# A layer's input normalisation: the meta rows first and through ScalarE, two tiles normalised by VectorE

## The chip, the cores and the metric

The kernel runs on one core of a Trainium2 chip. The metric is the device time of one execution in microseconds (us). Three runs of the kernel before gave 787.22, 789.19 and 789.69 us, a median of 789.19 us. The profiled execution took 788.36 us; its span, from the first to the last instruction, is 785.8 us.

## What is computed

The program is one layer of a hybrid model in float32, on 512 tokens of width 1024 and 16 learned meta tokens in front of them. The change lies in its first step only:

```python
def _layer_norm(x, g, b, eps=1e-5):
    mu = xf.mean(-1, keepdims=True)
    var = jnp.mean(jnp.square(xf - mu), -1, keepdims=True)
    return (xf - mu) * lax.rsqrt(var + eps) * g + b

h = jnp.concatenate([meta_tokens, x], axis=1)     # 16 + 512 rows of 1024
h = _layer_norm(h, ln_in_g, ln_in_b)
p = h @ w_in                                       # then split into the branches' inputs
```

Behind it come an mLSTM branch, a sparse-attention branch, their gated sum, a second layer norm, a mixture of 16 experts and a last layer norm.

## The kernel before

The five engines run programs of their own, written out by hand, and wait for each other on counting semaphores. A product of float32 matrices is made as three products of a high part and a low part (`hi*hi + lo*hi + hi*lo`). So each 128x2048 unit of weights that arrives in `raw` is split: ScalarE copies it to `w_hi` (`split_hi`, L725), VectorE subtracts to get `w_lo` (`split_lo`, L1681).

The head of the program, up to the first product, runs like this:

- **Loads.** SyncE's queue issues the four 128x1024 tiles of `x` into `xn` (L412), then the 16 meta rows into `xm` (L413), the gain and bias columns `lng` and `lnb` (L414, L415), and then the large pieces of weight unit 0 (L422). ScalarE itself issues the three narrow pieces of unit 0 (L730, four columns each) after GpSimd has zeroed `raw` (`zero_done`). ScalarE's program is in order, so it does nothing else until the third of these is issued.
- **Statistics.** VectorE takes two `bn_stats` (L1695), one `bn_aggr` (L1696) and one addition (L1697) for each tile, and then for the meta rows. The addition raises `var_ready`. GpSimd raises the variance to the power -0.5 (L572, `rstd_ready`), one value for each row. Between the first tiles it also builds the masks `tri_qs` and `tri_st` (L575 to L580). VectorE makes the shift, minus mean times rstd (`shift_in`, L1688, `shift_ready`).
- **Normalising.** ScalarE applies scale and shift to each tile in place (L733, `xn_ready`); VectorE does the meta rows (L1701, `xm_ready`).
- **Turns.** TensorE transposes each tile in eight blocks of 128x128 (L1163); block `c` of every tile goes to bank `c`. Bank `c` is complete when the last tile's block `c` is turned (`xt_done`).
- **Split of the turned input.** ScalarE splits unit 0 (`split_hi(0)`), then takes the banks one by one, applies gain and bias and writes `hT_hi` (L744 to L751). VectorE runs `split_lo(0)` and then writes `hT_lo` for each bank (L1717), with the meta columns between banks 1 and 2 (L1708 to L1711). TensorE transposes the meta rows (L1169) into bank 0 once ScalarE has left it.
- **First products.** TensorE multiplies weight unit 0 with the 528 columns of `hT_hi` and `hT_lo` (`first_unit`, recorded at L1129 to L1131, 96 matmuls of 264 columns), bank by bank as `lo_x` counts up. ScalarE then empties the result (L755 and on).

The program behind it depends on these products, and its weight loads are released by the splits (`lo_ready`).

Of the kernel before, what the change touches and what calls it, by code (L numbers as in the profile page):

```python
# [85 lines left out]
def build(nc, a, onehot, router_const, entries, no_token, slot_numbers, out, h_dram, table_row, negm_row, table_dram, h1_dram, list_dram, y_dram, zero_rows):  # L86
    w_in = a["w_in"][0].rearrange("(c p) n -> p c n", p=P)
    with ExitStack() as ctx:
# [14 lines left out]
        def little(name, shape, dtype=F32):  # L103
# [179 lines left out]
            var_ready rstd_ready xn_ready xt_done hi_x lo_x affine_m xm_ready shift_ready h_ready h_stored  # L283
# [126 lines left out]
        def _(sp):  # L410
            for i in range(TT):
                sp.dma_start(xn[:, i, :], a["x"][0, i * P:(i + 1) * P, :]).then_inc(x_loaded[i], 16)  # L412
            sp.dma_start(xm[:, :], a["meta_tokens"]).then_inc(x_loaded[TT], 16)  # L413
# [135 lines left out]
        def _(pool):  # L549
# [19 lines left out]
            for i in range(TT + 1):  # L569
                n = P if i < TT else META  # L570
                pool.wait_ge(q["var_ready"], i + 1)
                nc.gpsimd.tensor_tensor(rstd[0:n, i:i + 1], mv[0:n, i, 1:2], mhalf[0:n, 0:1], ALU.pow).then_inc(q["rstd_ready"], 1)  # L572
                pool.wait_ge(q["rstd_ready"], i + 1)
                if i == 0:
                    step(nc.gpsimd.memset(tri_qs[:, :], 0.0))  # L575
                    step(nc.gpsimd.affine_select(out=tri_qs[:, :], in_=tri_qs[:, :], compare_op=ALU.is_ge, fill=NOT_CAUSAL,
                                                 base=0, pattern=[[-1, P]], channel_multiplier=1))
                elif i == 1:
                    step(nc.gpsimd.memset(tri_st[:, :], 0.0))
                    step(nc.gpsimd.affine_select(out=tri_st[:, :], in_=tri_st[:, :], compare_op=ALU.is_ge, fill=NEG_MASK,  # L580
                                                 base=0, pattern=[[1, P]], channel_multiplier=-1))

            step(nc.gpsimd.memset(mask[:, 0:P], 0.0))
# [134 lines left out]
        def _(act):  # L718
# [12 lines left out]
            for i in range(TT):  # L731
                act.wait_ge(q["shift_ready"], i + 1)
                nc.scalar.activation(xn[:, i, :], xn[:, i, :], ACT.Identity, bias=shift0[:, i:i + 1], scale=rstd[:, i:i + 1]).then_inc(q["xn_ready"], 1)  # L733
            act.wait_ge(q["load_consts"], 16 * 2)
# [380 lines left out]
        def _(pe):  # L1115
# [43 lines left out]
            pe.wait_ge(q["const_done"], 1)  # L1159
            for i in range(TT):  # L1160
                pe.wait_ge(q["xn_ready"], i + 1)
                for c in range(KC):
                    mm = nc.tensor.transpose(bank[c][:, i * P:(i + 1) * P], xn[:, i, c * P:(c + 1) * P], ident[:, :])  # L1163
                    if i == TT - 1:
                        mm.then_inc(q["xt_done"], 1)
# [507 lines left out]
        def _(dve):  # L1673
# [10 lines left out]
            tiles = [(xn[:, i, :], P) for i in range(TT)] + [(xm[:, :], META)]  # L1684
            def shift_in(i):

                dve.wait_ge(q["rstd_ready"], i + 1)
                v.tensor_scalar(shift0[:, i:i + 1], mv[:, i, 0:1], rstd[:, i:i + 1], -1.0, ALU.mult, ALU.mult).then_inc(q["shift_ready"], 1)  # L1688

            for i, (x, n) in enumerate(tiles):  # L1690
                if i == TT:
                    shift_in(TT - 1)
                dve.wait_ge(x_loaded[i], 16)
                for hh in range(2):
                    step(v.bn_stats(stats[0:n, i, hh, :], x[0:n, hh * 512:(hh + 1) * 512]))  # L1695
                step(v.bn_aggr(mv[0:n, i, :], stats[0:n, i, :, :].rearrange("p a b -> p (a b)")))  # L1696
                v.tensor_scalar(mv[0:n, i, 1:2], mv[0:n, i, 1:2], LN_EPS, None, ALU.add).then_inc(q["var_ready"], 1)  # L1697
                if 0 < i < TT:
                    shift_in(i - 1)
            dve.wait_ge(q["rstd_ready"], TT + 1)  # L1700
            v.tensor_scalar(xm[:, :], xm[:, :], mv[0:META, TT, 0:1], rstd[0:META, TT:TT + 1], ALU.subtract, ALU.mult).then_inc(q["xm_ready"], 1)  # L1701
# [570 lines left out]
```

## Time and profile before

| what | value |
|---|---|
| median of three runs | 789.19 us |
| the profiled execution | 788.36 us |
| its span | 785.8 us |
| TensorE busy (matmul) | 737.2 us, 94% |
| VectorE busy | 597.8 us, 76% |
| ScalarE busy | 431.8 us, 55% |
| GpSimd busy | 79.9 us, 10% |
| mean granted TensorE clock | 0.975 |

How to read it: an engine's busy time says little on what one stage is worth, since stages have different limits. The head is read from the chain of work that ended last and from the timelines of the engines between 0 and 36 us, with start times counted from the start of the span.

### The profile page before, as it was taken

How to read it: one execution, taken by the hardware profiler on the slowest of the kernel's cores; microseconds unless marked ns; L12 is line 12 of the kernel's file. 1: busy time of each engine (PE TensorE's matmuls, PEld its weight loads, DVE VectorE, ACT ScalarE, POOL GpSimd, SP SyncE). 2: the span in 40 equal slices, each digit the busy share in tenths (PEclk: the TensorE clock that was granted, in tenths of full speed). 3: DMA queues.
4: the chain of work that ended last, by engine and by line, in shares of the span. 5: the costliest groups of instructions: out<-in, count | busy, mean ns of one | idle time of the engine just before them, and what ended most of it. 6: DMA issues, size and time to landing. Idle time of an engine off the chain costs nothing.

```text
span 785.8 us, 10936 instructions
## 1 busy us (share of the span) xinstructions
PE 737.2 (94%) x4030; PEld 600.3 (76%) x4032; DVE 597.8 (76%) x832; ACT 431.8 (55%) x513; POOL 79.9 (10%) x113
## 2 busy tenths in 40 slices
PE   3899999999999999999999688999999999999993
PEld 3877999986777777878888466888888888888871
DVE  6967999796864445523766789898899899899878
ACT  4643242346555445742220514787778878878745
POOL 6010000000110000000001111111112111212001
PEclk9999999999999999999999868999999999999997
DMA  9675223410363111342179856999999999999162
GB/s 260 169 218 183 88 73 94 156 54 1 114 266 106 55 54 55 108 161 97 64 216 408 297 177 211 339 395 397 397 389 405 392 402 391 399 399 365 62 237 107
DMA packets 104702, 172.16 MB, mean 219 GB/s; under 512 B 20860, under 2 KB 41596, under 8 KB 104472
## 3 DMA queue, kind: packets, MB, share of 16 engines
q1 hardware_dynamic: 94784, 152.84, 54.6%
q0 software_dynamic: 4608, 12.92, 4.2%
q10 hardware_dynamic: 5272, 5.90, 2.4%
q8 instruction: 24, 0.39, 0.2%
q14 instruction: 14, 0.11, 0.0%
HBM read 161.32 MB, written 21.10 MB: 232 GB/s over the span
## 4 chain that ended last, share of the span: by engine, by line
PE 87%; DVE 8%; ACT 3%; issue 1%; ACTq 1%; POOL 0%; DVEq 0%; POOLq 0%
PE low L1129 17%; PE low L1130 16%; PE low L1131 16%; PE wide L1129 8%; PE wide L1131 8%; PE wide L1130 8%; PE wide L1532 2%; PE low L1411 1%; PE low L1371 1%; PE wide L1342 1%; PE wide L1545 1%; PE low L1539 1%; DVE m_lo L1983 1%; DVE slots L2081 1%; ACTq L730 1%
## 5 line engine op out<-in xcount | busy, mean ns | idle before, releaser
L1983 DVE TENSOR_TENSOR m_lo<-m_raw,m_hi 128x2048 fp32r<-128x2048 f32 x95 | 215.0, 2290 | 30.3 <-ACT m_hi L990 29.6
L990 ACT ACTIVATE m_hi<-m_raw 128x2048 fp32r<-128x2048 f32 x95 | 179.6, 1918 | 24.2 <-PE low L1131 23.8
L1129 PE MATMUL low<-m_hi,xe_hi 128*128 128x512 f32 x256 | 103.9, 406 | 1.0 <-DVE xe_lo L2059 0.6
L1131 PE MATMUL low<-m_hi,xe_lo 128*128 128x512 f32 x256 | 101.3, 396 | 0.0
L1130 PE MATMUL low<-m_lo,xe_hi 128*128 128x512 f32 x256 | 100.8, 394 | 0.0
L1129 PE MATMUL low<-hT_hi,w_hi 128*128 128x512 f32 (+1 forms) x240 | 94.6, 394 | 3.9 <-DVE hT_lo L1717 2.5
L1681 DVE TENSOR_TENSOR w_lo<-raw,w_hi 128x2048 fp32r<-128x2048 f32 x28 | 64.1, 2290 | 38.2 <-ACT w_hi L725 38.0
L1130 PE MATMUL low<-hT_lo,w_hi 128*128 128x512 f32 (+1 forms) x240 | 92.2, 384 | 0.0
L1131 PE MATMUL low<-hT_hi,w_lo 128*128 128x512 f32 (+1 forms) x240 | 91.6, 381 | 0.0
L725 ACT ACTIVATE w_hi<-raw 128x2048 fp32r<-128x2048 f32 x28 | 53.5, 1909 | 16.5 <-PE wide L1131 8.3
L1129 PEld LDWEIGHTS low<-m_hi,xe_hi 128*128 128x128 f32 x256 | 48.8, 190 | 13.7 <-DVE m_lo L1983 3.0
L1131 PEld LDWEIGHTS low<-m_hi,xe_lo 128*128 128x128 f32 x256 | 48.6, 190 | 10.8
L1129 PEld LDWEIGHTS low<-hT_hi,w_hi 128*128 128x128 f32 x240 | 45.9, 191 | 13.7 <-issue 3.0
L1130 PEld LDWEIGHTS low<-m_lo,xe_hi 128*128 128x128 f32 x256 | 49.0, 191 | 9.4
L1129 PE MATMUL wide<-m_hi,hd_hi 128*128 128x512 f32 x128 | 51.5, 402 | 1.4 <-DVE hd_lo L2068 1.4
L1131 PEld LDWEIGHTS low<-hT_hi,w_lo 128*128 128x128 f32 x240 | 45.9, 191 | 8.9
L1130 PEld LDWEIGHTS low<-hT_lo,w_hi 128*128 128x128 f32 x240 | 45.9, 191 | 8.2 <-issue 0.2
L1131 PE MATMUL wide<-m_hi,hd_lo 128*128 128x512 f32 x128 | 50.1, 392 | 0.0
L1130 PE MATMUL wide<-m_lo,hd_hi 128*128 128x512 f32 x128 | 49.8, 389 | 0.0
L1129 PE MATMUL wide<-hT_hi,w_hi 128*128 128x264 f32 x128 | 36.9, 288 | 1.1 <-ACT relu L806 1.0
L1130 PE MATMUL wide<-hT_lo,w_hi 128*128 128x264 f32 x128 | 36.3, 284 | 0.0
L1131 PE MATMUL wide<-hT_hi,w_lo 128*128 128x264 f32 x128 | 36.3, 283 | 0.0
(402 smaller groups left out, 1408.6 us busy)
## 6 DMA issues: line engine op xcount, KB each, us to landing
m_raw<-in_w_gate SPq DMA_DIRECT2D x32, 1024.0 KB, 8.7
m_raw<-in_w_up SPq DMA_DIRECT2D x32, 1024.0 KB, 8.2
m_raw<-in_w_down SPq DMA_DIRECT2D x31, 1024.0 KB, 9.1
raw<-in_w_in SPq DMA_DIRECT2D x19, 1024.0 KB, 5.2
raw<-in_w_out SPq DMA_DIRECT2D x4, 1024.0 KB, 5.1
y<-y_dram SPq DMA_DIRECT2D x8, 512.0 KB, 6.6
table_dram<-table_row ACTq DMA_DIRECT2D x1, 2624.0 KB
strips<-table_dram SPq DMA_DIRECT2D x8, 264.0 KB, 4.2
```

The source lines that it names most:

```text
L725: nc.scalar.activation(w_hi[:, u % SPL, :], raw[:, u % RAW, :], ACT.Copy).then_inc(q["hi_ready"], 1)
L730: act.dma_start(unit3(raw, 0, 0)[:, :, to:to + n], src).then_inc(raw_loaded[0], 16)
L990: nc.scalar.activation(m_hi[n % MS][:, :], (m_spare if is_last(n, j) else m_raw[slot])[:, :], ACT.Copy).then_inc(q["m_hi_ready"], 1)
L1129: nc.tensor.matmul(outp, lh, rh, start=first, stop=False)
L1130: nc.tensor.matmul(outp, lh, rl, start=False, stop=False)
L1131: return nc.tensor.matmul(outp, ll, rh, start=False, stop=last)
L1342: nc.tensor.matmul(o, qaT[lo:lo + 64, pair, qb * P:(qb + 1) * P], khT[lo:lo + 64, pair, 0:META + nr], start=True, stop=False)
L1371: mm = nc.tensor.transpose(bank[1 + i % 2][:, j * P:(j + 1) * P], prob[:, 4 * (n % 2) + i, META + j * P:META + (j + 1) * P], ident[:, :])
L1411: mm = nc.tensor.matmul(place(i), v_h[:, j, h * AD:(h + 1) * AD], pT[:, j, i, :], start=False, stop=(j == qb))
L1532: mm = nc.tensor.transpose(wide[1][:, c * P:(c + 1) * P], xg[slot][:, c * P:(c + 1) * P], ident[:, :])
L1681: v.tensor_tensor(w_lo[:, u % SPL, :], raw[:, u % RAW, :], w_hi[:, u % SPL, :].bitcast(F32), ALU.subtract).then_inc(q["lo_ready"], 1)
L1983: v.tensor_tensor(m_lo[n % MS][:, :], (m_spare if is_last(n, j) else m_raw[n % MR])[:, :], m_hi[n % MS][:, :].bitcast(F32), ALU.subtract). ...
```

## The change

The meta rows are loaded first. Their statistics move from VectorE to ScalarE: a copy that sums, a scaling to minus the mean, a square that sums, and a scaling that gives the variance (`meta_var`). GpSimd takes the power for the meta rows right behind tile 0, so it waits for `meta_var` there. ScalarE normalises tile 0, then the meta rows, then tile 1, and goes on to `split_hi(0)`. VectorE normalises tiles 2 and 3 itself, without a shift. TensorE runs 16 products of the identity with itself, into a part of bank 7 that is overwritten later, before it waits for tile 0.

```diff
         @block.sync
+            sp.dma_start(xm[:, :], a["meta_tokens"]).then_inc(x_loaded[TT], 16)
             for i in range(TT):
                 sp.dma_start(xn[:, i, :], a["x"][0, i * P:(i + 1) * P, :]).then_inc(x_loaded[i], 16)
-            sp.dma_start(xm[:, :], a["meta_tokens"]).then_inc(x_loaded[TT], 16)
...
         @block.gpsimd
-            for i in range(TT + 1):
-                n = P if i < TT else META
+            for i in range(TT):
                 pool.wait_ge(q["var_ready"], i + 1)
-                nc.gpsimd.tensor_tensor(rstd[0:n, i:i + 1], mv[0:n, i, 1:2], mhalf[0:n, 0:1], ALU.pow).then_inc(q["rstd_ready"], 1)
-                pool.wait_ge(q["rstd_ready"], i + 1)
+                nc.gpsimd.tensor_tensor(rstd[:, i:i + 1], mv[:, i, 1:2], mhalf[:, 0:1], ALU.pow).then_inc(q["rstd_ready"], 1)
+                pool.wait_ge(q["rstd_ready"], i + 1 if i == 0 else i + 2)
+                if i == 0:
+                    pool.wait_ge(q["meta_var"], 1)
+                    nc.gpsimd.tensor_tensor(rstd[0:META, TT:TT + 1], mv[0:META, TT, 1:2], mhalf[0:META, 0:1], ALU.pow).then_inc(q["rstd_ready"], 1)
+                    pool.wait_ge(q["rstd_ready"], 2)
...
+            pool.sem_inc(q["var_ready"], 1)
...
         @block.scalar
-            for i in range(TT):
+            meta = lambda t: t[0:META, 0:1]
+            spare = tmpT[0:META, :, :].rearrange("p a b -> p (a b)")
+            act.wait_ge(x_loaded[TT], 16)
+            step(nc.scalar.activation(spare, xm[:, :], ACT.Copy, accum_out=meta(total2)))
+            step(nc.scalar.activation(meta(negmu2), meta(total2), ACT.Copy, scale=-1.0 / D))
+            step(nc.scalar.activation(spare, xm[:, :], ACT.Square, bias=meta(negmu2), accum_out=meta(spread2)))
+            nc.scalar.activation(mv[0:META, TT, 1:2], meta(spread2), ACT.Copy, scale=1.0 / D, bias=LN_EPS).then_inc(q["meta_var"], 1)
+            for i in range(2):
                 act.wait_ge(q["shift_ready"], i + 1)
                 nc.scalar.activation(xn[:, i, :], xn[:, i, :], ACT.Identity, bias=shift0[:, i:i + 1], scale=rstd[:, i:i + 1]).then_inc(q["xn_ready"], 1)
+                if i == 0:
+                    act.wait_ge(q["rstd_ready"], 2)
+                    step(nc.scalar.activation(meta(var2), meta(negmu2), ACT.Copy, scale=rstd[0:META, TT:TT + 1]))
+                    nc.scalar.activation(xm[:, :], xm[:, :], ACT.Identity, bias=meta(var2), scale=rstd[0:META, TT:TT + 1]).then_inc(q["xm_ready"], 1)
...
         @block.tensor
+            for _ in range(16):
+                nc.tensor.matmul(bank[7][:, (TT - 1) * P:TT * P], ident[:, :], ident[:, :], start=True, stop=True)
             for i in range(TT):
-                pe.wait_ge(q["xn_ready"], i + 1)
+                pe.wait_ge(q["xn_ready"] if i < 2 else q["shift_ready"], i + 1)
...
         @block.vector
             def shift_in(i):
-                dve.wait_ge(q["rstd_ready"], i + 1)
+                dve.wait_ge(q["rstd_ready"], i + 1 if i == 0 else i + 2)
                 v.tensor_scalar(shift0[:, i:i + 1], mv[:, i, 0:1], rstd[:, i:i + 1], -1.0, ALU.mult, ALU.mult).then_inc(q["shift_ready"], 1)
-            for i, (x, n) in enumerate(tiles):
-                if i == TT:
-                    shift_in(TT - 1)
+            for i in range(TT):
...
-                if 0 < i < TT:
+                if 0 < i < 3:
                     shift_in(i - 1)
-            dve.wait_ge(q["rstd_ready"], TT + 1)
-            v.tensor_scalar(xm[:, :], xm[:, :], mv[0:META, TT, 0:1], rstd[0:META, TT:TT + 1], ALU.subtract, ALU.mult).then_inc(q["xm_ready"], 1)
+            for i in range(2, TT):
+                dve.wait_ge(q["rstd_ready"], i + 2)
+                v.tensor_scalar(xn[:, i, :], xn[:, i, :], mv[:, i, 0:1], rstd[:, i:i + 1], ALU.subtract, ALU.mult).then_inc(q["shift_ready"], 1)
```

## Rows read from the trace of the kernel before

**Rows 1.** The page: the last chain's shares of the span by engine.

```profile
PE 87%; DVE 8%; ACT 3%; issue 1%; ACTq 1%; POOL 0%; DVEq 0%; POOLq 0%
```

**Rows 2.** The chain that ended last, by time: start us, us, what.

```profile
3.17 0.68 ACTq L730
...
3.88 4.82 ACTq L730
...
10.03 4.47 ACT xn L733 x4
...
14.57 1.91 ACT w_hi L725
...
16.57 2.29 DVE w_lo L1681
...
22.19 0.59 PE low L1129
...
34.19 0.61 ACT kidx L755
```

**Rows 3.** Timeline, SyncE's queue: start us, us, queue line operation out<-in xcount.

```profile
0.81 1.82 SPq L412 DMA_DIRECT2D xn<-in_x  x4
2.67 0.60 SPq L413 DMA_DIRECT2D xm<-in_meta_tokens  x1
```

**Rows 4.** DMA queues, 7.0 to 7.5 us: packets, MB, share of 16 engines.

```profile
q1 hardware_dynamic: 50, 0.20, 99.5%
q10 hardware_dynamic: 49, 0.00, 5.5%
```

**Rows 5.** Timeline, ScalarE, last layer norm: first and last instruction of one tile's statistics.

```profile
766.68 1.06 ACT L1109 ACTIVATE y<-h 128x1024 f32<-128x1024 f32 x1 [3.27 <-DVE h L2215]
...
769.37 0.20 ACT L1112 ACTIVATE var<-spread 128x1 f32<-128x1 f32 x1
```

**Rows 6.** Timeline, VectorE, 4 to 16 us.

```profile
4.29 1.42 DVE L1695 BATCH_NORM_STATS2 stats<-xn 128x6 f32<-128x512 f32 x2 [4.29 <-DMA xn<-in_x]
...
5.99 0.15 DVE L1697 TENSOR_SCALAR mv<-mv 128x1 f32<-128x1 f32 x1
...
12.40 0.21 DVE L1688 TENSOR_SCALAR shift<-mv,rstd 128x1 f32<-128x1 f32 x1 [0.60 <-POOL rstd L572]
12.53 1.39 DVE L1695 BATCH_NORM_STATS2 stats<-xm 16x6 f32<-16x512 f32 x2
...
15.04 0.80 DVE L1701 TENSOR_SCALAR xm<-xm,mv,rstd 16x1024 f32<-16x1024 f32 x1 [0.72 <-POOL rstd L572]
```

**Rows 7.** Timeline, GpSimd, 6 to 19 us.

```profile
6.30 0.56 POOL L572 TENSOR_TENSOR rstd<-mv,mhalf 128x1 f32<-128x1 f32 x1 [0.72 <-DVE mv L1697]
...
7.27 0.29 POOL L576 TENSOR_SCALAR_AFFINE_SELECT tri_qs<-tri_qs 128x128 f32<-128x128 f32 x1
...
15.42 0.58 POOL L584 TENSOR_SCALAR_AFFINE_SELECT mask<-mask 128x128 bf16<-128x128 bf16 x1
...
16.64 2.30 POOL L588 TENSOR_TENSOR fold<-fold,ident 128x16 f32<-128x16 f32 x1
```

**Rows 8.** Timeline, TensorE, 11 to 49 us.

```profile
11.41 1.08 PE L1163 MATMUL low<-ident,xn 128*128 128x128 f32 x4 [11.41 <-ACT xn L733]
...
15.51 0.60 PE L1163 MATMUL wide<-ident,xn 128*128 128x128 f32 x4
...
17.93 0.64 PE L1169 MATMUL low<-ident,xm 16*128 16x16 f32 x8 [0.95 <-ACT hT_hi L751]
...
47.99 1.02 PE L1224 MATMUL wide<-oneh,relb 32*8 32x512 f32 x2
```

**Rows 9.** Timeline, ScalarE, 16 to 18 us: the second step on bank 0.

```profile
17.16 0.63 ACT L751 ACTIVATE hT_hi<-tmpT 128x512 fp32r<-128x512 f32 x1
```

**Rows 10.** Busy time by stretch: PE, PEld, DVE, ACT, POOL, PEclk, DMA share, GB/s.

```profile
24.00:25.00 1.00, 1.00 (x7) 1.00 (x7) 0.88 (x3) 0.94 (x2) 0.00 (x0) 0.50 0.40 8
...
28.00:34.00 6.00, 6.00 (x52) 6.00 (x51) 5.67 (x6) 1.00 (x1) 0.00 (x0) 1.00 0.86 303
```

More of the change, by code:

```diff
@@ L282, in build @@
             load_consts load_late
-            var_ready rstd_ready xn_ready xt_done hi_x lo_x affine_m xm_ready shift_ready h_ready h_stored
+            var_ready rstd_ready xn_ready xt_done hi_x lo_x affine_m xm_ready meta_var shift_ready h_ready h_stored
             hi_ready lo_ready
@@ L1681, in split_lo @@
                 v.tensor_tensor(w_lo[:, u % SPL, :], raw[:, u % RAW, :], w_hi[:, u % SPL, :].bitcast(F32), ALU.subtract).then_inc(q["lo_ready"], 1)
-            tiles = [(xn[:, i, :], P) for i in range(TT)] + [(xm[:, :], META)]
             def shift_in(i):
-                dve.wait_ge(q["rstd_ready"], i + 1)
+                dve.wait_ge(q["rstd_ready"], i + 1 if i == 0 else i + 2)
                 v.tensor_scalar(shift0[:, i:i + 1], mv[:, i, 0:1], rstd[:, i:i + 1], -1.0, ALU.mult, ALU.mult).then_inc(q["shift_ready"], 1)
-            for i, (x, n) in enumerate(tiles):
-                if i == TT:
-                    shift_in(TT - 1)
+            for i in range(TT):
                 dve.wait_ge(x_loaded[i], 16)
                 for hh in range(2):
-                    step(v.bn_stats(stats[0:n, i, hh, :], x[0:n, hh * 512:(hh + 1) * 512]))
-                step(v.bn_aggr(mv[0:n, i, :], stats[0:n, i, :, :].rearrange("p a b -> p (a b)")))
-                v.tensor_scalar(mv[0:n, i, 1:2], mv[0:n, i, 1:2], LN_EPS, None, ALU.add).then_inc(q["var_ready"], 1)
-                if 0 < i < TT:
+                    step(v.bn_stats(stats[:, i, hh, :], xn[:, i, hh * 512:(hh + 1) * 512]))
+                step(v.bn_aggr(mv[:, i, :], stats[:, i, :, :].rearrange("p a b -> p (a b)")))
+                v.tensor_scalar(mv[:, i, 1:2], mv[:, i, 1:2], LN_EPS, None, ALU.add).then_inc(q["var_ready"], 1)
+                if 0 < i < 3:
                     shift_in(i - 1)
-            dve.wait_ge(q["rstd_ready"], TT + 1)
-            v.tensor_scalar(xm[:, :], xm[:, :], mv[0:META, TT, 0:1], rstd[0:META, TT:TT + 1], ALU.subtract, ALU.mult).then_inc(q["xm_ready"], 1)
+            for i in range(2, TT):
+                dve.wait_ge(q["rstd_ready"], i + 2)
+                v.tensor_scalar(xn[:, i, :], xn[:, i, :], mv[:, i, 0:1], rstd[:, i:i + 1], ALU.subtract, ALU.mult).then_inc(q["shift_ready"], 1)
             wide_c = lambda t: t[:, :].rearrange("p (c o) -> p c o", o=1).to_broadcast([P, KC, META])
```

## The prediction

> **What bounds the kernel now.** I read the page first: the chain of work that ended last lies to 87% on TensorE, with 8% on VectorE, 3% on ScalarE, and no share for a data transfer [rows 1]. So what comes first in time hands its delay on: a head that is longer by some microseconds makes the whole longer by as much, unless a wait for something that doesn't come out of the head stands in between. The chain shows none.
>
> Then I read that chain in order of time for the head [rows 2]. The reader is to see that it begins neither on VectorE nor with the input tiles. It begins with ScalarE's own third DMA issue, which holds the engine from 3.88 to 8.70 us. Tile 0 follows at 10.03 us (a table load lies between), four tiles in 4.47 us, the split of unit 0 (1.91 us from 14.57), and VectorE's `w_lo`, which starts at 16.57 us. TensorE's products start in earnest at 22.19 us, and ScalarE takes their result at 34.19 us. The start of `w_lo` is the number that I follow: VectorE's low parts of the banks are queued behind it, and TensorE waits for these.
>
> **ScalarE's start.** The change puts ScalarE's new work behind that same third issue, and nothing in it makes the issue shorter. Why it is long: between 7.0 and 7.5 us the queue of SyncE moved 50 packets of 4 KB each and ScalarE's queue 49 of 16 bytes [rows 4], one for one, so ScalarE's thousands of small packets can only run down once the input tiles are through. In the new order the meta rows stand ahead of the tiles. An issue of a tile takes 1.82/4 = 0.45 us and the meta rows' one took 0.60 [rows 3], so the tiles come 0.45 to 0.6 us later. ScalarE is then free between 8.70 us (if the end of the issue doesn't move) and 9.3; I take 9.15, since what the small packets wait for is the end of the tiles. The table load must still come first: from the issue's end to tile 0 it was 10.03 - 8.70 = 1.33 us [rows 2], so the first new instruction starts at 10.45 to 10.5; I go on with 10.45.
>
> **Statistics of the meta rows on ScalarE.** The last layer norm runs the same four operations on a tile; from the start of the copy to the end of the variance it took 769.37 + 0.20 - 766.68 = 2.89 us [rows 5]. That row has 128 partitions and the new one 16; two `bn_stats` took 1.42 us on 128 partitions and 1.39 on 16 [rows 6], so I count it in full. `meta_var` comes at 13.34, and tile 0 starts at 13.25 (instructions overlap by about 0.1: four tiles of 1.23 take 4.6 us). Before, it started at 10.03. This is the main cost: 2.9 us ahead of everything on an engine that already began the chain. What is taken from ScalarE (tiles 2 and 3, 2.3 us) lies behind it.
>
> **The new waits.** GpSimd waits for `meta_var` right after tile 0, and behind that wait are queued the powers of tiles 1, 2 and 3. Its steps: 0.16 us to react (6.30 against VectorE's end at 6.14), 0.56 for the power, 14.06; the mask `tri_qs`, from 6.86 to 7.56 in the old order, 0.70; the power of tile 1, done by 15.38 [rows 6, 7]. VectorE has had nothing to do since tile 2: its `shift_in(1)` stands ahead of the statistics of tile 3. Left alone it would be done with these early: tile 0 lands at 4.29 + 0.45, each tile's statistics take 5.99 + 0.15 - 4.29 = 1.85 us [rows 6], so tile 3 would be through near 12.2. Now the shift runs from 15.41 and tile 3's statistics from 15.55, and its variance is there at 17.40. ScalarE meanwhile: tile 0 to 14.48; a 0.2 us scaling and the meta rows' normalisation (I take the 1.23 us of a tile) to 15.85; tile 1 from 15.75 to 16.95; the split of unit 0 from 16.85 to 18.75.
>
> **VectorE's two tiles.** A tensor-scalar over 1024 elements of a row took 0.80 us [rows 6]. Tile 2 runs from 17.30 to 18.10. The power of tile 3 is asked for at 17.55. If nothing disturbs it, it is done at 18.11, tile 3 is normalised by 18.94, and `w_lo` starts at 18.86, as the overlap goes. But the trace shows GpSimd slowed beside VectorE: a select of 0.29 us took 0.58 when it began at 15.42, with VectorE's 0.80 us instruction running to 15.84, and a `fold` addition of 128x16 elements took 2.30 us, from 16.64 to 18.94, with `w_lo` running to 18.86 [rows 6, 7, 2]. Both ended 0.1 to 0.2 us behind VectorE. So the power ends between 18.2 (0.1 behind tile 2) and 18.66 (0.56 behind it), and `w_lo` starts between 18.95 and 19.4. I take 19.1, nearer the rows. The reason that the Trainium skill gives (SBUF — State Buffer, Who interferes with whom) is that VectorE in its two-port mode and GpSimd share one port pair, which the first comer holds for its whole instruction. By that rule alone the power can't start before 18.10 and the whole 0.56 us follows, the late end of my bracket; by no such rule the sum would be 0.25 us less than I take. Those rows side with the rule, and only the size is open.
>
> **The sum.** `w_lo` starts at 19.1 instead of 16.57: +2.5 us. ScalarE's split, done at 18.75, isn't what comes last any more. From there VectorE and ScalarE do the same work as before. Removed from VectorE: 1.79 us of meta statistics, 0.80 of meta rows and two shifts, against two tiles of 0.80 added; with the waits ahead of it none of this is seen.
>
> **The turns and the idle products.** A float32 product of 512 columns took about 0.86 us at the full clock (two records, 1.02 to the end of the second) [rows 8], so one of 128 columns takes 0.21 there and 0.43 at half. The 16 products start at 5.6 us and take 3.4 to 6.8; they are over by 12.4 at the latest, while tile 0 is only ready at 14.5. They cost nothing, and by that gap they also help little. Before, four turns took 1.08 us at 11.41, and 0.60 at 15.51, ends included, so a tile of eight takes about 1.7 us at the slow pace and 0.9 at the fast one [rows 8]. Now they come in pieces: tile 0 at 14.5 for 1.7 us at the slow pace, tile 1 from 17.0 to 18.7, tile 2 then, tile 3 from 19.3 to 19.6 on. If they are fast by tile 2, bank 0 is complete at 19.9 and ScalarE's two steps on it (16.4 to 17.79 before, 1.4 us [rows 2, 9]) are done by 21.3, before `w_lo` ends at 21.4. If they stay slow, bank 0 comes at 20.8, the first low part waits until 22.2, and that costs 0.7 us. In the first products the clock was at 0.50 in 24 to 25 us and at 1.00 from 28 us on [rows 10], that is, 1.2 and 2.4 GHz; before its fall TensorE had been idle for some 2.5 us after the meta rows' turns, which ended at 18.57 [rows 8]. The new idle stretch there is shorter by about 0.8 us. If the clock is kept, the 3.4 us of matmuls from 22.19 at half the clock would run in 1.7, but TensorE would wait for low parts that VectorE makes at some 1.2 us a bank; of the 1.7 us I estimate that 0.5 would be left. I count nothing for it.
>
> **Against the runs.** The profiled execution of 788.36 us becomes 790.9. It lies 0.83 us under the median of the runs, so the forecast for a median is 789.19 + 2.5 = 791.7.
>
> **The rivals.**
> - *As summed*: +2.5, with ScalarE free at 8.7 to 9.3 and the power's bracket from +1.9 to +3.0. Chance 0.58.
> - *The turns are late too*: they stay slow up to tile 3 and the power takes its late end. +2.5 + 0.3 + 0.7 = +3.5, 792.7. For it speaks that TensorE idles before tile 0 and before tile 1; against it, that before it ran fast by its third tile [rows 8]. Chance 0.12.
> - *The clock stays up in the first products*: +2.0, 791.2. Chance 0.10.
> - *Faster: ScalarE's third issue no longer stalls.* In the new order ScalarE's first issue meets one tile fewer ahead of it (SyncE is at tile 3 by 2.64 us, where it was at the meta rows). If the third then took 0.68 us as the second did [rows 2], ScalarE would be free at 4.6, the meta statistics would be done by 8.75, tile 1 by 12.4, the split by 14.2, and VectorE, with `shift_in(1)` at 10.8, would start `w_lo` at 14.5: 2.1 us less, 787.1. This is what the change needs to pay; it decides from a release of ScalarE before 9.15 - 2.5 = 6.6 us on. Against it stands the one-for-one exchange of packets [rows 4], by which the small packets can't be through before the tiles are. Chance 0.11.
> - *It isn't handed on*: something later takes up the delay, and the time is 789.2. The chain shows no such wait. Chance 0.09.
>
> **How the numbers follow.** The likeliest case gives 791.7. Noise of the medians, by the spread of the three runs, is about 1 us to either side. The case of the stall removed lies below the range, and the range takes in the others but for their tails: 789.0 to 793.2. A measurement of this kernel can tell about 0.3%, 2.4 us, from no change, and the forecast lies on that line. Slower by more than that: half of the first case and a bit, most of the second, a little of the third, 0.47. Within it: the other half of the first, most of the third, the last, and half of the faster one, 0.45. Faster: 0.08.
>
> **What would show it.** In the profile after: ScalarE's third issue ends at 8.7 to 9.3 us; its first sum over the meta rows starts near 10.45; GpSimd's second power waits until about 13.5; VectorE idles 5 us ahead of the shift of tile 1; `w_lo` starts near 19.1; ScalarE takes the first result near 36.7; and the rest of the timeline is that of before, 2.5 us later. A third issue that ends before 6.6 us would refute the forecast, and so would statistics of the meta rows that run before it. A start of `w_lo` near 19 with an unchanged total would put the error in the handing on.

## The result and the profile after

| what | before | after |
|---|---|---|
| median of 12 runs | 788.17 us (786.09 to 790.71) | 791.02 us (789.61 to 792.65) |
| ratio, 95% interval | | 1.0033 (1.0021 to 1.0045) |
| profiled execution, its span | 788.36, 785.8 us | 791.33, 789.6 us |

The kernel became slower by 0.33%, some 2.6 us by the ratio and 2.85 by the medians. The three runs of before that stood ahead of the prediction had a median of 789.19 us; the twelve of the table, these three among them, have 788.17.

The chain that ended last, by time, in the kernel after (start us, us, what), to be held against [rows 2]:

```profile
3.92 5.03 ACTq L734
8.98 1.28 ACT L738
10.27 1.16 ACT tmpT L738 x2
...
13.16 1.13 ACT xn L744
...
15.66 1.23 ACT xn L744
16.94 1.12 PE low L1180 x4
...
20.86 0.79 ACT tmpT L764
...
22.34 0.69 DVE hT_lo L1732
...
37.61 0.61 ACT kidx L770
```

ScalarE's third DMA issue still begins the chain and ends at 8.95 us (8.70 before). The meta rows' statistics stand behind it, from 10.27 to 13.16 us, on the engine that was already last. From 16.94 us on the chain runs through TensorE's turns, which it had not touched before, and no longer through `w_lo`. The first result leaves the banks at 37.61 us instead of 34.19: +3.42 us.

VectorE of the kernel after, timeline (start us, us, engine, line, operation, out<-in, xcount, and in brackets the idle time and its releaser), the head and three later instructions:

```profile
15.23 0.21 DVE L1704 TENSOR_SCALAR shift<-mv,rstd 128x1 f32<-128x1 f32 x1 [5.01 <-POOL rstd L571]
...
17.12 0.80 DVE L1716 TENSOR_SCALAR xn<-xn,mv,rstd 128x1024 f32<-128x1024 f32 x1
18.37 0.87 DVE L1716 TENSOR_SCALAR xn<-xn,mv,rstd 128x1024 f32<-128x1024 f32 x1 [0.44 <-POOL rstd L571]
19.16 2.37 DVE L1698 TENSOR_TENSOR w_lo<-raw,w_hi 128x2048 fp32r<-128x2048 f32 x1
22.34 0.69 DVE L1732 TENSOR_TENSOR hT_lo<-tmpT,hT_hi 128x512 fp32r<-128x512 f32 x1 [0.81 <-ACT hT_hi L766]
...
102.90 2.28 DVE L1698 TENSOR_TENSOR w_lo<-raw,w_hi 128x2048 fp32r<-128x2048 f32 x1
...
445.73 1.29 DVE L2027 SCALAR_TENSOR_TENSOR h<-h,mv,g 128x1024 f32<-128x1024 f32 x1 [0.93 <-PE wide L1478]
...
749.90 2.29 DVE L1998 TENSOR_TENSOR m_lo<-m_raw,m_hi 128x2048 fp32r<-128x2048 f32 x1
```

VectorE's first low part and the same three late instructions in the kernel before, its timeline:

```profile
18.78 0.70 DVE L1717 TENSOR_TENSOR hT_lo<-tmpT,hT_hi 128x512 fp32r<-128x512 f32 x1
...
99.48 2.28 DVE L1681 TENSOR_TENSOR w_lo<-raw,w_hi 128x2048 fp32r<-128x2048 f32 x1
...
442.31 1.28 DVE L2012 SCALAR_TENSOR_TENSOR h<-h,mv,g 128x1024 f32<-128x1024 f32 x1 [0.93 <-PE wide L1461]
...
747.70 2.29 DVE L1983 TENSOR_TENSOR m_lo<-m_raw,m_hi 128x2048 fp32r<-128x2048 f32 x1
```

The first low part starts 3.56 us later than before (22.34 against 18.78). From the first result on the delay is handed on without loss: +3.42 us there, +3.42 at 99.48 and +3.42 at 442.31. At 747.70 it is 2.20, and the spans differ by 3.8. In between the granted clock differs. Busy time by stretch (span, PE, PEld, DVE, ACT, POOL, PEclk, DMA share, GB/s), before and then after:

```profile
446.00:452.00 6.00, 0.12 (x4) 0.13 (x5) 5.15 (x25) 5.02 (x3) 0.00 (x0) 0.50 0.83 277
...
760.00:762.00 2.00, 2.00 (x10) 1.66 (x9) 1.06 (x2) 0.69 (x1) 0.00 (x0) 1.00 1.03 422
```

```profile
446.00:452.00 6.00, 1.77 (x36) 1.10 (x28) 5.02 (x17) 4.46 (x7) 0.00 (x0) 1.00 0.99 335
...
760.00:762.00 2.00, 2.00 (x6) 1.52 (x6) 2.00 (x2) 0.00 (x0) 0.00 (x0) 0.50 1.02 412
```

The profile of before had the low level from 446 us and the one after only from 452; near 760 us it is the other way round. Such falls differ from execution to execution (more below), so two single profiles can be off by over a microsecond against each other. Only the medians speak of the total; the profiles speak of the head.

TensorE of the kernel after, timeline, 5 to 22 us:

```profile
5.64 6.71 PE L1176 MATMUL wide<-ident 128*128 128x128 f32 x32 [5.64 <-POOL ident_b L566]
14.35 0.65 PE L1180 MATMUL low<-ident,xn 128*128 128x128 f32 x4 [2.00 <-ACT xn L744]
...
16.94 1.12 PE L1180 MATMUL low<-ident,xn 128*128 128x128 f32 x4 [1.31 <-ACT xn L744]
...
20.40 1.06 PE L1180 MATMUL low<-ident,xn 128*128 128x128 f32 x4
```

The idle products run down at 12.35 us. Tile 0's turns are fast (0.65 us for the first four), and from tile 1 on all of them are slow (1.06 to 1.12), where [rows 8] had 0.60 by the third tile. The granted clock was 1.00 from 14 to 15 us and 0.50 from 16 to 21 us. Bank 0 is complete only at 20.86 us, so VectorE, done with `w_lo` at 21.5, waits 0.81 us.

### The profile page after: what moved, and what is told of

Read it like the earlier page. It is cut to its first block, busy times and chain, and to the rows that moved or that the text cites. A ratio compares the mean times of both kernels' runs of the same rounds, so it can differ in the third digit from the quotient of the medians.

```text
span 789.6 us, 11003 instructions
## 1 busy us (share of the span) xinstructions
PE 742.3 (94%) x4064; PEld 604.7 (77%) x4064; DVE 596.8 (76%) x827; ACT 433.3 (55%) x519; POOL 80.1 (10%) x113
## 4 chain that ended last, share of the span: by engine, by line
PE 87%; DVE 8%; ACT 3%; issue 1%; ACTq 1%; POOL 0%; DVEq 0%; POOLq 0%
PE low L1144 17%; PE low L1145 17%; PE low L1146 17%; PE wide L1144 8%; PE wide L1145 8%; PE wide L1146 8%; PE wide L1549 2%; DVE slots L2096 1%; DVE m_lo L1998 1%; PE low L1428 1%; PE low L1388 1%; PE wide L1359 1%; PE low L1556 1%; ACTq L734 1%; PE wide L1366 1%
```

## Experiments

Each kernel ran beside the kernel before on the same chip, in twelve runs unless said otherwise. The expectations were on record before the runs. The four comparisons had medians of before of 788.15, 788.05, 788.72 and 788.47 us.

### What in the change costs the time

**Without the idle products** (`no_idle`).

```diff
-            for _ in range(16):
-                nc.tensor.matmul(bank[7][:, (TT - 1) * P:TT * P], ident[:, :], ident[:, :], start=True, stop=True)
```

> The changed kernel without the 16 idle products. In the changed kernel's profile they end at 12.35 us, the turns begin fast at 14.35, fall to the slow pace by tile 1 and stay slow to 22.3; ScalarE then waits 2.2 us for bank 0. Theory A (the products raise the clock too early, and it falls in the middle of the turns): without them the turns start slow at 14.35, are fast by tile 2 or 3 as in the kernel before (some 4 us after their start), bank 0 is complete near 19.7 instead of 20.8, the first low part starts near 21.5 instead of 22.3, and ScalarE takes the first result near 36.8 instead of 37.6: 0.8 us less. Theory B (the products do no harm; the turns are slow because they come in pieces): first result at 37.6, no change. Rival C (they help, since tile 0 is turned fast): first result later than 37.6. VectorE's w_lo should start at 19.16 in every case.

790.34 us, ratio 1.0026 (1.001 to 1.0043). TensorE's timeline, 14 to 22 us:

```profile
14.74 1.09 PE L1178 MATMUL low<-ident,xn 128*128 128x128 f32 x4 [14.74 <-ACT xn L744]
...
17.24 1.12 PE L1178 MATMUL low<-ident,xn 128*128 128x128 f32 x4 [0.56 <-ACT xn L744]
...
20.06 0.60 PE L1178 MATMUL low<-ident,xn 128*128 128x128 f32 x4
```

Without the products the turns begin slow and end fast; with them it is the other way round. The granted clock (the last column but two) didn't fall here, not even where four turns took 1.09 us:

```profile
14.00:21.00 7.00, 5.70 (x32) 5.19 (x32) 4.91 (x8) 5.58 (x6) 5.23 (x11) 1.00 1.03 305
```

Bank 0 is taken at 20.37 us, although ScalarE's issue had ended 0.31 us later here (9.26), and the first low part starts at 21.85 instead of 22.34, right behind `w_lo` (19.47 us, 2.37 us long), so the turns hold up nothing any more. The first result comes at 36.38 us instead of 37.61. Only 0.49 of these 1.23 us are the turns. The rest is the first products: in this profile the clock stayed at 1.00 during them, and in that of the changed kernel it was 0.50 from 26 to 28 us. So the products don't help, and in the one profile of each kernel the turns end later with them. In the medians the difference is 0.7 us, with intervals that overlap: the total doesn't settle it.

**The third narrow piece issued by SyncE** (`third_on_sp`): the stall in ScalarE's issue is gone, the rest of the change stands. By the order of the pieces in `units[0]`, SyncE issues it between the large piece of 256 KB and that of 512 KB, not behind both, so it also puts a load of small packets ahead of the last large one.

```diff
-                    if u or n > MH:
+                    if u or n > MH or to == 96:
...
-                if n <= MH:
+                if n <= MH and to != 96:
```

> The changed kernel with one edit: the third narrow piece of weight unit 0 is issued by SyncE's queue behind the large pieces, so ScalarE issues two instead of three. Theory (ScalarE's third issue, 3.9 to 8.95 us, holds the new statistics back): ScalarE is free at 3.9, the table load ends at 5.2, the meta variance is ready near 8.1 instead of 13.2, GpSimd's powers and VectorE's tile 3 follow without the 5 us wait, and w_lo starts near 14.3 instead of 19.16; the first result comes near 32 instead of 37.6, some 2 us before that of the kernel before (34.19), and the total is about 2 us under the kernel before (786). Rival (the statistics cost what they cost, wherever the issue ends, and the piece that is moved arrives too late): w_hi waits for the weights near 16 to 17 us, w_lo starts at 17 to 18, and the total lies within 1.5 us of the kernel before.

788.97 us, ratio 1.0006 (0.999 to 1.0022). ScalarE's timeline, 1 to 17 us:

```profile
2.64 1.40 ACTq L734 DMA_DIRECT2D raw<-in_w_in  x2
...
15.01 1.91 ACT L729 ACTIVATE w_hi<-raw 128x2048 fp32r<-128x2048 f32 x1 [2.41 <-DMA raw<-in_w_in]
```

ScalarE is free at 4.04 us, and the loss against before is gone from the medians: what the change costs, it costs because it stands behind the stalled issue. Nothing is gained either. ScalarE has both tiles done by 12.6 us and then waits 2.41 us for weight unit 0. `w_lo` starts at 17.03, and the expectation of 14.3 is refuted; the rival, by which the split waits for the weights, came true with a wait that ended at 15.01. What landed last wasn't the moved piece (issued at 9.90 us, 3.4 us to landing) but the 512 KB piece behind it, at 10.76 + 4.2 = 14.96 us (SyncE's timeline, then the view of its DMA issues: KB each, median us from issue to landing):

```profile
10.76 0.66 SPq L422 DMA_DIRECT2D raw<-in_w_in  x1
```

```profile
raw<-in_w_in SPq DMA_DIRECT2D x1, 512.0 KB, 4.2
```

There is a second limit behind the one that was removed: **the landing of unit 0**. It can be read in the kernel before as well, where nobody waits for it. The same two views have the last large piece there:

```profile
8.76 1.29 SPq L422 DMA_DIRECT2D raw<-in_w_in  x1
```

```profile
raw<-in_w_in SPq DMA_DIRECT2D x1, 512.0 KB, 5.7
```

It landed at 8.76 + 5.7 = 14.46 us, 0.1 us ahead of the split at 14.57 [rows 2].

**GpSimd's meta power last, the meta rows behind tile 1** (`power_last`): the statistics stay on ScalarE, VectorE's 5 us wait goes.

```diff
-                if i == 0:
-                    pool.wait_ge(q["meta_var"], 1)
-                    nc.gpsimd.tensor_tensor(rstd[0:META, TT:TT + 1], ...)
...
+            pool.wait_ge(q["meta_var"], 1)
+            nc.gpsimd.tensor_tensor(rstd[0:META, TT:TT + 1], ...)
...
-                if i == 0:
-                    act.wait_ge(q["rstd_ready"], 2)
+                if i == 1:
+                    act.wait_ge(q["rstd_ready"], TT + 1)
```

> The changed kernel with GpSimd's power for the meta rows behind those of the four tiles, and ScalarE's normalising of the meta rows behind tile 1; nothing else. It takes VectorE's 5.0 us wait ahead of tile 1's shift away and leaves ScalarE's 2.9 us of statistics ahead of tile 0. If the statistics on ScalarE are the whole cost and the wait behind GpSimd only fills time: VectorE normalises tiles 2 and 3 by 13.9, ScalarE splits unit 0 at 16.8 as now, w_lo starts at about 18.6 instead of 19.16 (behind w_hi), the turns are complete earlier so that ScalarE doesn't wait for bank 0, and the first result is near 36.3 instead of 37.6. If the wait on GpSimd were the main cost, w_lo would start near 16.6 and the first result come near 34.2, as before the change. If the turns alone were late, w_lo stays near 19.2 and the result comes near 36.8.

789.93 us, ratio 1.0026 (1.0009 to 1.0043). VectorE's timeline, 12 to 22 us:

```profile
13.51 0.81 DVE L1715 TENSOR_SCALAR xn<-xn,mv,rstd 128x1024 f32<-128x1024 f32 x1 [0.44 <-POOL rstd L571]
19.04 2.29 DVE L1697 TENSOR_TENSOR w_lo<-raw,w_hi 128x2048 fp32r<-128x2048 f32 x1 [4.71 <-ACT w_hi L728]
21.25 0.68 DVE L1731 TENSOR_TENSOR hT_lo<-tmpT,hT_hi 128x512 fp32r<-128x512 f32 x1
```

Tiles 2 and 3 are done by 14.3 us instead of 19.2, and `w_lo` starts only 0.12 us earlier: its wait has another name now, ScalarE's split at 17.03 us. The queue behind GpSimd filled time that ScalarE's statistics would have cost anyway. The statistics' 2.9 us are the price; the 5 us idle time is not. Bank 0 is taken at 19.06 us without a wait for the turns, although the 16 products stand ahead of them as in the changed kernel. TensorE's timeline:

```profile
14.59 1.12 PE L1179 MATMUL low<-ident,xn 128*128 128x128 f32 x4 [2.65 <-ACT xn L743]
...
18.75 0.60 PE L1179 MATMUL low<-ident,xn 128*128 128x128 f32 x4
```

Here the granted clock was 0.50 from 15 to 17 us and 1.00 again from 18: the same products, and the last turns are fast.

**Statistics of the meta rows back on VectorE, as its first work** (`meta_dve`): GpSimd takes their power first, ScalarE normalises tiles 0 and 1, splits, and takes the meta rows behind the split.

```diff
-            step(nc.scalar.activation(spare, xm[:, :], ACT.Copy, accum_out=meta(total2)))
...
+            dve.wait_ge(x_loaded[TT], 16)
+            for hh in range(2):
+                step(v.bn_stats(stats[0:META, TT, hh, :], xm[:, hh * 512:(hh + 1) * 512]))
```

> The changed kernel with the statistics of the meta rows back on VectorE, but as its first work, in the time in which it waits for tile 0; ScalarE does tile 0, tile 1, the split of unit 0, and then the meta rows. The meta rows are loaded first, VectorE does tiles 2 and 3, and the idle products stay. Theory (what costs is ScalarE's statistics behind its third issue, not the moved load nor VectorE's two tiles): ScalarE starts tile 0 at 10.3, splits unit 0 from 12.6 to 14.5, VectorE ends the meta statistics near 5.0 and tile 3 near 14.0, w_lo starts at 14.5 instead of 19.16 (before the change: 16.57), the first result comes near 32.5, and the total is 1.5 to 2 us under the kernel before (786 to 786.5). Rival (the moved load or VectorE's share of the tiles costs by itself): w_lo at 16.5 or later, total at or over the kernel before.

788.50 us, ratio 1.0006 (0.9992 to 1.002). VectorE works on the meta rows from 2.88 to 4.7 us, when no tile has landed yet. ScalarE's tiles are done by 13.2 us, and again the split waits for the weights, from ScalarE's timeline:

```profile
10.80 2.39 ACT L736 ACTIVATE xn<-xn,shift,rstd 128x1024 f32<-128x1024 f32 x2
14.69 1.91 ACT L727 ACTIVATE w_hi<-raw 128x2048 fp32r<-128x2048 f32 x1 [1.51 <-DMA raw<-in_w_in]
```

`w_lo` starts at 16.71 us, not at 14.5 as expected. The two cures, a released ScalarE and statistics elsewhere, end at the same floor and at the same ratio.

### The floor: what the landing of unit 0 depends on

**The kernel before with the meta load first** (`load_first_only`): SyncE's load of `xm` moved ahead of the tiles, nothing else.

> The kernel before with one edit: SyncE loads the meta rows ahead of the four tiles. Theory (the moved load delays ScalarE's third issue by a part of the 0.45 us that the tiles come later, and no more): the issue ends between 8.7 and 9.2 us instead of 8.70, w_lo starts at 16.6 to 17.1 instead of 16.57, and the total is 0 to 0.5 us over the kernel before. Rival (the load order is a large part of the loss): w_lo at 18 or later and the total 1.5 us or more over.

788.22 us, ratio 1.0001 (0.9986 to 1.0016). The issue ends at 9.24 us and `w_lo` starts at 17.18, 0.6 later than before, where the prediction had counted 0.45 us for the moved load. In the total it can't be seen: the interval reaches from 1.1 us less to 1.3 us more.

**The kernel before with the third piece on SyncE** (`third_on_sp_before`): the edit of `third_on_sp` alone.

> The kernel before with one edit: the third narrow piece of weight unit 0 is issued by SyncE behind the large pieces. In the changed kernel this edit freed ScalarE at 4.07 us and brought w_lo no further than 17.03, since the split waited until 15.01 us for the weights themselves. Theory (the landing of unit 0 is a floor of the head, whoever normalises): ScalarE is through with tile 3 near 13.8, then waits for the weights until 14.6 to 15.1, w_lo starts at 16.6 to 17.1, and the total is that of the kernel before, within 1 us. Rival (ScalarE's third issue is what bounds the head of the kernel before): w_lo at 15.7, total 0.9 us less.

789.06 us, ratio 1.001 (0.9997 to 1.0023). ScalarE is free at 3.82 us, its four tiles are done by 14.7, and it still waits:

```profile
15.15 1.91 ACT L725 ACTIVATE w_hi<-raw 128x2048 fp32r<-128x2048 f32 x1 [0.46 <-DMA raw<-in_w_in]
```

Taking the stall away alone gained nothing before the change: the 512 KB piece, again issued behind the moved narrow one, lands at 11.00 + 4.1 = 15.10 us. What the stall costs with the landing left where it was isn't shown by this run, as its edit moves both.

**Columns behind both weight units** (`weights_first`): `meta_dve`, with the loads of `lng` and `lnb` (4 KB each) moved behind units 0 and 1, and the waits for them behind the splits.

```diff
-            sp.dma_start(lng[:, :], ...)
-            sp.dma_start(lnb[:, :], ...)
...
             load(0)
             load(1)
+            sp.dma_start(lng[:, :], ...)
+            sp.dma_start(lnb[:, :], ...)
...
-            dve.wait_ge(q["load_consts"], 16 * 2)
             split_lo(0)
+            dve.wait_ge(q["load_consts"], 16 * 2)
```

> The kernel with the meta statistics as VectorE's first work (where the split waited for the weights to 14.69 us and w_lo started at 16.71), with the gain and bias columns, 1024 packets of 4 bytes each, loaded behind weight units 0 and 1 instead of ahead of them, and the waits for them behind the splits of unit 0. Theory (unit 0 lands late because small packets stand ahead of it): ScalarE splits unit 0 right behind tile 1 at 12.9 to 13.2, w_lo starts near 15.0, the meta rows' normalisation is through by 16.2, bank 0 is taken near 16.2, and the first low part starts near 17.6 instead of 19.1; total 1 to 1.5 us under the kernel before. Rival (the landing is set by something else): the split still waits to 14 us or later, total as that kernel, 0 to 0.5 us over the kernel before.

788.92 us, ratio 1.0011 (0.9999 to 1.0023). The split waits 2.50 us for the weights and starts at 15.50 us. The 512 KB piece did come earlier: SyncE issued it at 3.64 us, and with 9.0 us to landing it was there at 12.64. What came last was ScalarE's third narrow piece, at 3.82 + 11.7 = 15.52 us, by ScalarE's timeline and the view of the DMA issues:

```profile
3.82 5.48 ACTq L732 DMA_DIRECT2D raw<-in_w_in  x1
```

```profile
raw<-in_w_in ACTq DMA_DIRECT2D x1, 16.0 KB, 11.7
```

With the columns out of the way the large pieces are early, and the narrow piece on ScalarE's queue takes their place as the last to land.

**Both together** (`combined`): `weights_first` with the third piece on SyncE, and the meta rows normalised ahead of the split.

> All that paid or might pay: the meta statistics as VectorE's first work, the third narrow piece issued by SyncE, gain and bias columns behind the weights, ScalarE normalises tile 0, tile 1 and the meta rows and then splits unit 0. Theory: ScalarE is free at 4.1, tile 0 runs from 8.1 to 9.3, tile 1 to 10.5 or behind its shift, the meta rows to 12, the split starts at 12 to 13, w_lo starts when VectorE has normalised tile 3, near 14.3, and the first low part near 16.6 instead of 18.78: total 1.5 to 2.2 us under the kernel before. Rival (the weights still land near 14.5): w_lo at 16.5, total equal to the kernel before within 0.5 us.

788.86 us, ratio 1.0006 (0.9993 to 1.0019). ScalarE's timeline, 13 to 19 us:

```profile
13.39 1.91 ACT L727 ACTIVATE w_hi<-raw 128x2048 fp32r<-128x2048 f32 x1 [0.37 <-DMA raw<-in_w_in]
17.69 0.78 ACT L752 ACTIVATE tmpT<-low,lnb,lng 128x512 f32<-128x512 f32 x1 [2.39 <-DMA lnb<-in_ln_in_b]
```

The floor has moved: the split starts 1.2 us earlier than in [rows 2]. But the columns now come last, and bank 0 waits 2.39 us for `lnb`. One wait has taken the other's place.

**Columns between units 0 and 1** (`columns_next`): `combined`, with both column loads ahead of `load(1)`.

```diff
             load(0)
+            sp.dma_start(lng[:, :], ...)
+            sp.dma_start(lnb[:, :], ...)
             load(1)
-            sp.dma_start(lng[:, :], ...)
-            sp.dma_start(lnb[:, :], ...)
```

> The combined kernel with one edit: the gain and bias columns are loaded behind weight unit 0 and ahead of unit 1. In the combined kernel w_lo started at 15.33 us, 1.2 us before that of the kernel before, but bank 0 couldn't be taken until the bias column had landed at 17.69. Theory (the columns are the last floor of the head, and unit 1, first needed near 27 us, can give way): the columns land by 15.5 to 16, ScalarE takes bank 0 between 15.4 and 16.2, the first low part starts near 17.6 (18.78 before), the first result comes near 33.5 to 34, and the total is 0.5 to 1.2 us under the kernel before. Rival (another load or the clock takes it back): first low part at 18.5 or later, total equal to the kernel before or above it.

786.03 us in 6 runs, ratio 0.996 (0.9947 to 0.9973): faster than both kernels. ScalarE's timeline, 13 to 17 us:

```profile
13.45 1.92 ACT L727 ACTIVATE w_hi<-raw 128x2048 fp32r<-128x2048 f32 x1 [0.34 <-DMA raw<-in_w_in]
15.27 0.77 ACT L752 ACTIVATE tmpT<-low,lnb,lng 128x512 f32<-128x512 f32 x1
```

and VectorE's:

```profile
15.39 2.29 DVE L1686 TENSOR_TENSOR w_lo<-raw,w_hi 128x2048 fp32r<-128x2048 f32 x1 [0.96 <-ACT w_hi L727]
17.60 0.71 DVE L1728 TENSOR_TENSOR hT_lo<-tmpT,hT_hi 128x512 fp32r<-128x512 f32 x1
```

Neither the weights nor the columns hold up anything for long, and the first low part starts at 17.60 us, 1.18 before the 18.78 of the kernel before. The first result comes at 33.62 us, 0.57 before. The median's gain is larger than the head explains: 3.2 us by the ratio (2.1 to 4.2 by its interval), against 0.5 to 1.2 expected. Where the rest comes from isn't shown.

**The same without the idle products** (`columns_no_idle`).

> The same kernel without the 16 idle products. They run from 5.6 to 11.4-12 us and tile 0 is ready at 9.7, so they delay its turns, but bank 0 is complete only after tile 3, near 14.7. Theory (products ahead of the turns neither help nor harm where the turns don't set the end): same first low part within 0.2 us, total within 0.5 us of the kernel with them. Rival (without them the turns are slow to the end): bank 0 is complete 0.3 to 0.9 us later and ScalarE takes it later.

786.38 us, ratio 0.9969 (0.9956 to 0.9982), the same within the intervals, and the first low part starts at 17.50 us. No effect of the products can be seen here.

**The loads' order alone** (`loads_only`): the kernel before with the third piece on SyncE, the columns behind unit 0 and the waits behind the splits. ScalarE normalises all four tiles as before.

> The kernel before with only the load edits of the faster kernel: the third narrow piece issued by SyncE, gain and bias columns behind unit 0 and ahead of unit 1, the waits for them behind the splits of unit 0. The meta rows are loaded and treated as in the kernel before, ScalarE normalises all four tiles, no idle products. It tells whether the gain of that kernel (ratio 0.996) is the loads' alone. Theory (both are needed: with the weights there by 13.4 us, ScalarE's four tiles are the next bound): the third and fourth tile run from 12.3 to 14.7 behind their shifts, the split of unit 0 from 14.6, w_lo starts at 16.5, the first low part at 18.8, as in the kernel before, and the total is within 0.7 us of it. Rival (the loads alone bring it): w_lo at 15.4, first low part at 17.6, total 1.5 us or more under the kernel before.

787.13 us, ratio 0.9985 (0.997 to 1.0), a gain that isn't clear of noise. The weights no longer hold up the split, which runs at 14.26 us right behind tile 3; `w_lo` starts at 16.19 and the first low part at 18.40. In the profiles' heads the loads' order brings 0.38 us of the 1.18 at the first low part, and by the ratios about 1.2 of 3.2 us, with intervals that touch. The rest came with the other edits of `columns_next` together: VectorE takes tiles 2 and 3 from ScalarE and the meta rows' statistics first. They weren't measured apart. In the profiles the two halves need each other: with the tiles shared and the weights landing at 14.6 us or later (`meta_dve`, `third_on_sp`), `w_lo` started at 16.71 and 17.03 us, and the median didn't fall.

### The turns' clock

**Products up to the turns and between them** (`turns_filled`): 23 products ahead instead of 16, and 7 between the turns of tiles 0 and 1.

```diff
-            for _ in range(16):
+            for _ in range(23):
...
+                if i == 0:
+                    for _ in range(7):
+                        nc.tensor.matmul(bank[7][:, (TT - 1) * P:TT * P], ident[:, :], ident[:, :], start=True, stop=True)
```

> The changed kernel with 23 idle products ahead of the turns and 7 more between the turns of tile 0 and tile 1, so that TensorE is hardly idle from 5.6 us to the end of the turns. In the changed kernel the turns of tiles 1 to 3 ran at the slow pace and bank 0 was taken at 20.86 us. Theory (the pace fell because TensorE was idle before and between the turns): all turns run fast, bank 0 is taken at 19.6 to 19.9, the first low part starts near 21.5 instead of 22.34, the first result near 36.7 instead of 37.61, and the total is 0.5 to 0.9 us under the changed kernel, still 1.5 to 2 us over the kernel before. Rival (the pace doesn't depend on the gaps): bank 0 at 20.8 and the total as the changed kernel.

789.72 us, ratio 1.0013 (1.0002 to 1.0025). TensorE's timeline, 5 to 24 us:

```profile
5.64 7.03 PE L1176 MATMUL wide<-ident 128*128 128x128 f32 x46 [5.64 <-POOL ident_b L566]
14.48 0.66 PE L1180 MATMUL low<-ident,xn 128*128 128x128 f32 x4 [1.82 <-ACT xn L744]
...
15.41 1.73 PE L1185 MATMUL wide<-ident 128*128 128x128 f32 x14
...
19.43 0.66 PE L1180 MATMUL low<-ident,xn 128*128 128x128 f32 x4 [0.22 <-DVE xn L1719]
```

All turns are fast now. Bank 0 is taken at 19.80 us instead of 20.86, and the first low part starts at 21.59 instead of 22.34, right behind `w_lo`. But the first result comes at 37.64 us, where 36.7 was expected and the changed kernel had 37.61: in this profile the clock was at the low level from 23 us on, and the first products, which start at 23.86 us, ran at it until 29.5. By the ratios, (1.0033 - 1.0013) x 788, the kernel is some 1.6 us faster than the changed one, more than the 0.5 to 0.9 expected, but the two intervals still touch and the profile shows no gain behind the head. So with the gaps filled the turns stayed fast in this profile; a gain in the total isn't shown. Products between the meta rows' turns and the first products weren't tried, since no bank is free there.

## Why the prediction came out as it did

- **The start of ScalarE.** Taken as 9.15 us for the end of the issue, within 8.7 to 9.3; measured 8.95 in this execution. In six other executions with the meta load first and the same three pieces on ScalarE it was 9.08 to 9.47, so 9.15 is a fair middle. Tile 0 had landed at 4.73, as counted (4.74). The rival by which the stall goes away didn't happen.
- **Statistics and new waits.** The statistics took 2.89 us, as the row of the last layer norm said, although 16 partitions and not 128 were at work. VectorE's wait ahead of the shift was 5.01 us (5 predicted), tile 3's variance came at 17.20 (17.40) and the power of tile 3 ended 0.41 us behind VectorE's instruction, inside the bracket of 0.1 to 0.56. `w_lo` started at 19.16 us (19.1). This hit is in part luck: everything up to the last power ran 0.2 us ahead of the sum, since the issue ended at 8.95 and not 9.15, and the power took some 0.2 us longer than the sum's middle. By the Trainium skill (SBUF — State Buffer, Who interferes with whom) the second comer is blocked for the whole of the first one's instruction; that alone would have put the end of the power at 17.92 + 0.56 = 18.48 us. It was at 18.33. The trace sides with the blocking, but the wait was shorter than the rule gives by 0.15 us. Of the two rows that the prediction argued from, the `fold` one ran beside `w_lo`, a subtraction of two tensors and no tensor-scalar, so only the first is the same case as here.
- **What is late next.** This step failed in the profile: the sum took the turns as "fast by tile 2", bank 0 in time at 19.9 us, and nothing for their lateness. They were slow from tile 1 to tile 3, bank 0 came at 20.86, and 0.81 us of waiting were added ahead of the first low part. That is the rival with a chance of 0.12, in its first half; the power's late end, its second half, stayed away. The tail of the turns was fast when the products were left out (`no_idle`) and when they were carried on between the turns (`turns_filled`), and slow with the 16 as the change has them. But it was fast too in `power_last`, with the same 16, where the clock had fallen earlier and was back by the third tile. So the late turns go with a fall of the granted clock to 0.50; that the 16 products bring it about is not shown.
- **The clock in the first products.** It fell again, to 0.50 from 26 to 28 us, so that the rival by which it stays up (chance 0.10) didn't happen, although TensorE's idle stretch ahead of them was shorter, 1.59 us instead of 2.51. `no_idle` shows what it would have been worth: from the first low part to the first result 14.53 us at a clock of 1.00 throughout, 15.27 in the changed kernel and 15.41 before, 0.7 to 0.9 us where 0.5 was estimated.
- **The handing on.** +3.42 us at the first result (the sum said +2.5) went through the whole of the first 440 us unchanged. The rival that something takes up the whole delay fell.
- **The total.** 791.02 us against 791.7 forecast, but over a before of 788.17 instead of 789.19: the loss was 2.6 to 2.85 us where the sum said 2.5. Two things hide in this closeness: the base was 1.0 us too high, and a term of 0.8 us was left out. The profile of after shows 3.42, because in it the turns were slow. In how many of the other eleven executions they were can't be read directly. There is a hint: none of the twelve had a mean granted clock of 0.981 or more (0.970 to 0.979), while 3 of 12 in `no_idle`, 3 of 12 in `power_last` and 17 of the 35 executions of the kernel before that ran beside these did. How much of the 0.8 us is in the median stays open.
- **The price of the rival on the faster side.** That ScalarE free at 4.6 us gives `w_lo` at 14.5 and a time of 787.1, decided from 6.6 us on, was wrong, though it didn't touch the forecast. `third_on_sp` freed ScalarE at 4.04 and `w_lo` started at 17.03, with a time of before. I had not asked when the weights land. In the chain the split starts right behind tile 3, so their landing, at 14.46 us, is covered; it stands only in the loads' own rows. How low `w_lo` could come once they land earlier, 15.39 us, `columns_next` shows.

## What to carry to other kernels

Ahead of moving work to an engine, see what that engine does first in the span: here it was stuck in a DMA issue, and 2.9 us moved behind that cost 2.6 to 2.85 us at the end. Two limits lay within 0.1 us of each other at 14.5 us, ScalarE's tiles and the landing of the weights; taking away ScalarE's tiles alone gave nothing, the reordered loads alone 0.15%, within the noise, and both together 0.3 to 0.4%. When a wait is removed, price what is next from when its data land, piece by piece, since the last one can be the smallest. Move tiny-packet loads to where the first consumer needs them, neither ahead of the weights nor behind all of them.

## What the runs showed of the hardware that I had not expected

- **Small packets cost by number, not by bytes.** Two column loads of 4 KB each, moved behind the weights, brought the 768 KB of unit 0's large pieces and its narrow ones in 1.6 us earlier once the third narrow piece was off ScalarE (15.01 in `third_on_sp`, 13.39 in `combined`). With that piece left on ScalarE (`weights_first`) the 512 KB landed at 12.64 us and the 16 KB of the narrow piece only at 15.52. It goes with [rows 4], where two queues exchanged packets one for one whatever their size. The Trainium skill says the same (DMA: Bandwidth & Descriptors, Queues, rings and completion order): each DMA engine takes turns between the queues it has work for, a packet at a time.
- **Slow turns come with and without a fall of the granted clock.** In the kernel after it was 0.50, which is 1.2 GHz, from 16 to 21 us, and four turns took 1.06 to 1.12 us. In the kernel before and in `no_idle` the first turns took as long, 1.08 and 1.09 us, in stretches where the granted clock was 1.00 (11 to 16 and 14 to 21 us), and the last ones 0.60 in the same stretches. So the profile's granted clock alone doesn't tell the pace of these turns; what made the first ones slow isn't shown.
- **The clock's falls are not the same in two executions.** The router stage at 446 us had the low level from 452 to 462 us after and from 446 to 464 us before, and near 760 us only the profile of after fell. Of the 35 executions of the kernel before that ran beside `no_idle`, those with a mean granted clock of 0.984 took 786.30 to 787.62 us and those with 0.972 took 789.30 to 790.68: the same kernel, 3 us apart. In the head alone the stretch from the first low part to the first result took from 14.53 us (`no_idle`, clock at 1.00) to 16.24 us (`combined`, low level from 18 to 27 us).
- **GpSimd beside VectorE.** A power of 0.56 us took 0.98 us when asked for during a 0.80 us instruction of VectorE, and ended 0.41 us behind it; VectorE then sat idle for 0.44 us. Sharing two tiles costs that gap each time: `power_last`, `third_on_sp` and `columns_next` all show 0.44 us.
